# Two feed-forward layers of an eight-core Trainium2 kernel: the slice of 256 joined to a slice of 512

**Profiler page.** One profiled execution on the slowest core, in us unless ns is written; L12 is line 12 of the kernel. 1 busy time (PEld: TensorE's weight loads), 2 busy tenths in 40 slices (PEclk: granted clock), 3 DMA queues, 4 the chain that ended last, 5 costly groups with the idle time before them and its releaser, 6 DMA issues.

```text
span 1602.4 us, 23896 instructions; the slowest of 8 cores (1584.5 to 1602.4 us)
## 1 busy us (share of the span) xinstructions
PE 1479.8 (92%) x8572; PEld 724.3 (45%) x8572; DVE 752.6 (47%) x1266; ACT 446.2 (28%) x646; POOL 50.3 (3%) x106
## 2 busy tenths in 40 slices
PE   4889964899899999999998999999999999999995
PEld 1345563454343444444444445554344444444442
DVE  2443333466557453443556546545525261615356
ACT  3523343344210101111044544643010101010244
POOL 0000000000000000000000000000000000000000
PEclk9899985889999999999999999999999999999997
DMA  8357699901034021211202766552303040211013
GB/s 203 90 112 177 146 188 183 141 1 27 1 71 108 12 53 27 53 27 33 47 1 54 132 106 123 107 111 52 76 4 76 1 79 1 56 24 27 0 76 141
DMA packets 52222, 118.21 MB, mean 74 GB/s; under 512 B 6943, under 2 KB 34079, under 8 KB 44142
## 3 DMA queue, kind: packets, MB, share of 16 engines
q0 software_dynamic: 12672, 68.43, 23.9%
q1 hardware_dynamic: 39438, 48.27, 12.5%
HBM read 162.36 MB, written 24.44 MB: 117 GB/s over the span
## 4 chain that ended last, share of the span: by engine, by line
PE 79%; DMA 7%; DVE 5%; SPq 4%; issue 3%; ACT 3%; DVEq 0%; ACTq 0%; POOLq 0%
PE ps L372 64%; PE ps L399 5%; PE ps L549 4%; SPq L1519 3%; PE ps L384 2%; DMA csc<-STG 2%; DVE XT L1084 1%; PE ps L467 1%; DVE HT L973 1%; DMA CH<-csc 1%; DMA gsc<-GST 1%; DMA XT<-xt 1%; DMA RA<-w_pw 1%; PE ps L429 1%; ACT L740 1%
## 5 line engine op out<-in xcount | busy, mean ns | idle before, releaser
L372 PE MATMUL ps<-HT,RB 128*128 128x512 bf16 x3328 | 733.7, 381 | 4.4 <-DVE XT L1084 2.8
L372 PEld LDWEIGHTS ps<-HT,RB 128*128 128x128 bf16 x3328 | 323.2, 98 | 391.3 <-issue 12.9
L372 PE MATMUL ps<-HID,RB 128*128 128x512 bf16 (+1 forms) x1760 | 331.1, 344 | 19.5 <-DVE XT L1084 16.0
L1084 DVE TENSOR_TENSOR XT<-ps,XT 128x512 f32<-128x512 f32 (+1 forms) x480 | 267.6, 594 | 46.8 <-PE ps L372 46.5
L372 PEld LDWEIGHTS ps<-HID,RB 128*128 128x128 bf16 x1760 | 150.1, 98 | 197.4 <-issue 40.3
L1077 DVE TENSOR_TENSOR HID<-ps,SGB 128x512 bf16<-128x512 f32 (+1 forms) x110 | 64.1, 597 | 245.1 <-PE ps L372 222.0
L1077 DVE TENSOR_TENSOR HID<-ps,SG 128x512 bf16<-128x512 f32 (+1 forms) x110 | 64.0, 596 | 228.0 <-PE ps L372 198.8
L806 ACT ACTIVATE SGB<-ps 128x512 f32<-128x512 f32 (+1 forms) x110 | 57.1, 522 | 362.5 <-PE ps L372 361.4
L806 ACT ACTIVATE SG<-ps 128x512 f32<-128x512 f32 (+1 forms) x110 | 57.2, 522 | 354.2 <-PE ps L372 341.5
L399 PE MATMUL ps<-HT,RA 128*128 128x512 bf16 x512 | 122.8, 397 | 16.7 <-DMA RA<-w_pw 9.9
L732 ACT ACTIVATE HT<-XT 128x1024 bf16<-128x1024 f32 (+1 forms) x58 | 79.0, 1377 | 101.1 <-DVE XT L1084 48.1
(11 more groups left out here) (144 smaller groups left out, 867.1 us busy)
## 6 DMA issues: line engine op xcount, KB each, us to landing
RB<-w_in POOLq DMA_DIRECT2D x16, 1024.0 KB, 10.9
RB<-w_gate POOLq DMA_DIRECT2D x10, 1024.0 KB, 12.0
RB<-w_up POOLq DMA_DIRECT2D x10, 1024.0 KB, 7.6
RB<-w_down POOLq DMA_DIRECT2D x10, 1024.0 KB, 7.7
csc<-STG SPq DMA_DIRECT2D x16, 544.0 KB, 7.2
RB<-w_out POOLq DMA_DIRECT2D x8, 1024.0 KB, 13.1
y_p<-YF SPq DMA_DIRECT2D x8, 1024.0 KB, 3.9
XT<-xt SPq DMA_DIRECT2D x6, 1024.0 KB, 17.3
```

Of the source, the lines that this page charges most:

```text
L372: ins = pe.matmul(PS[b][:, :cols], w, x, start=(i == 0), stop=(i == len(pairs) - 1))
L1084: dve.tensor_tensor(out=xtile(t, m), in0=PS[banks.of[("dm", l, s, t, m)]][:, :w], in1=xtile(t, m), op=ALU.add).then_inc(*n.tick("xd", l, s ...
```

**Starting point.**

| | us |
|---|---|
| device time, median of 3 | 1606.98 (1604.29 to 1617.38) |
| the profiled execution | 1604.47 |
| span of its slowest core | 1602.4 |
| TensorE (PE) busy | 1479.8 (92%) |
| VectorE (DVE) busy | 752.6 (47%) |
| ScalarE (ACT) busy | 446.2 (28%) |
| PE share of the chain that ended last | 79% |
| DVE share of the chain that ended last | 5% |

**Reference program.**

```python
def _swiglu(h, w_gate, w_up, w_down):
    return (jax.nn.silu(h @ w_gate) * (h @ w_up)) @ w_down
...
        xp = xp + _swiglu(_rmsnorm(xp, ffn_norm_g[i]), ffn_w_gate[i], ffn_w_up[i], ffn_w_down[i])
        xs = xs + _swiglu(_rmsnorm(xs, ffn_norm_g[i]), ffn_w_gate[i], ffn_w_up[i], ffn_w_down[i])
```

**Change tried.** The tiles of the slice of 256 are joined to those of one slice of 512 in each layer (slice 3 of layer 0, slice 2 of layer 1), which gets six tiles. A layer then has five slices. The wide slice takes five ring blocks: gate and up of four tiles, one block with gate and up of two more, and two blocks for the third product. `HID` holds six tiles, and layer 1's SG buffers lie elsewhere. The first slice of layer 1 is now one of 512 and still goes token tile by token tile; the norm statistics of t = 3 and 4 stand behind its first token tile as before.

```diff
-FFN0 = [(0, 512), (2560, 256)] + [(512 * s, 512) for s in range(1, 5)]
-FFN1 = [(2560, 256)] + [(512 * s, 512) for s in range(5)]
+WIDE = [3, 2]
+LAST = 4
+
+
+def tiles_of(l, s):
+
+    return 6 if s == WIDE[l] else 4
+
...
+def slice_blocks(l, s):
+    if s == WIDE[l]:
+        return [("gate", l, s), ("up", l, s), ("gateup2", l, s), ("down", l, s), ("down2", l, s)]
+    return [("gate", l, s), ("up", l, s), ("down", l, s)]
...
+    for s in range(1, LAST):
+        out += [(0, s, j, t) for j in range(tiles_of(0, s)) for t in range(NT)]
+    out += [(0, LAST, j, t) for t in range(NT) for j in range(4)]
+    out += [(1, 0, j, t) for t in range(NT) for j in range(4)]
+    for s in range(1, LAST):
+        out += [(1, s, j, t) for j in range(tiles_of(1, s)) for t in range(NT)]
+    out += [(1, LAST, j, t) for t in range(NT) for j in range(4)]
...
-    SG1 = [at(f"SGB_{i}", [128, 512], F32, 57856 + 2048 * i) for i in range(2)]
-    HID = [at("HID0", [128, 4, TT], BF16, 45056), at("HID1", [128, 4, TT], BF16, 40960)]
+    SG1 = [at(f"SGB_{i}", [128, 512], F32, 96768 + 2048 * i) for i in range(2)]
+    HID = [at("HID0", [128, 6, TT], BF16, 45056), at("HID1", [128, 6, TT], BF16, 40960)]
...
+            product(("gm", l, s, j, t), [(gates[j][:, k, :], ht(t, k)) for k in range(8)], w)
+            product(("um", l, s, j, t), [(ups[j][:, k, :], ht(t, k)) for k in range(8)], w)
+
+        def down(l, s, t, downs):
             t0, w = TILES[t]
+            nj = len(downs)
             pe.wait_ge(*n.at("hid", l, s, nj - 1, t))
             for m in range(8):
-                product(("dm", l, s, t, m), [(wd[:, jj, m * 128:(m + 1) * 128], HID[l][:, jj, t0:t0 + w]) for jj in range(nj)], w)
+                product(("dm", l, s, t, m), [(downs[j][:, m * 128:(m + 1) * 128], HID[l][:, j, t0:t0 + w]) for j in range(nj)], w)
...
+
+            at_ = {k: BLOCK_AT[(k, l, s)] for k, _, _ in slice_blocks(l, s)}
+            gate, up, wd = view_kn(at_["gate"]), view_kn(at_["up"]), view_jn(at_["down"])
+            gates = [gate[:, :, j * 128:(j + 1) * 128] for j in range(4)]
+            ups = [up[:, :, j * 128:(j + 1) * 128] for j in range(4)]
+            downs = [wd[:, j, :] for j in range(4)]
+            if s != WIDE[l]:
+                return [at_["gate"], at_["up"]], [at_["down"]], gates, ups, downs
+            more = ring(at_["gateup2"])[:].rearrange("p (a k n) -> p a k n", a=2, k=8)
+            wd = view_jn(at_["down2"], 2)
+            for j in range(2):
+                gates.append(more[:, 0, :, j * 128:(j + 1) * 128])
+                ups.append(more[:, 1, :, j * 128:(j + 1) * 128])
+                downs.append(wd[:, j, :])
+            return [at_["gate"], at_["up"], at_["gateup2"]], [at_["down"], at_["down2"]], gates, ups, downs
...
+        def ffn_slice(l, s, site, tile_first=False, after_tile=None):
+            nj = tiles_of(l, s)
+            firsts, thirds, gates, ups, downs = slice_views(l, s)
+            ready(firsts[:2])
+            order = [(j, t) for t in range(NT) for j in range(nj)] if tile_first else [(j, t) for j in range(nj) for t in range(NT)]
+            for j, t in order:
+                if (j, t) == (4, 0):
+                    ready(firsts[2:])
+                gate_up(l, s, j, t, gates, ups, site)
+                if (l, s, j, t) == (0, 2, 1, 4):
                     row_sums()
-            n.mark(("done", ig), ("um", l, s, nj - 1, 4))
-            n.mark(("done", iu), ("um", l, s, nj - 1, 4))
-            pe.wait_ge(*n.at(*block_ready(idn)))
+                if tile_first and (j, t) == (nj - 1, 0):
+                    after_tile()
+                if (j, t) == (3, 4):
+                    over(firsts[:2], ("um", l, s, 3, 4))
+            over(firsts[2:], ("um", l, s, nj - 1, 4))
+            ready(thirds)
             for t in range(NT):
-                down(l, s, t, wd, nj)
-            n.mark(("done", idn), ("dm", l, s, 4, 7))
+                down(l, s, t, downs)
+            over(thirds, ("dm", l, s, 4, 7))
...
+        def last_f1_stats():
+            norm_stat("f1", 3)
+            norm_stat("f1", 4)
+
+        ffn_slice(1, 0, "f1", tile_first=True, after_tile=last_f1_stats)
+        for s in range(1, LAST):
             ffn_slice(1, s, "f1")
...
+                act.wait_ge(*n.at("sm", 4, 0, 1))
...
+            names = {"gate": w_gate, "up": w_up, "down": w_down}
+            if kind == "gateup2":
+                pool.dma_start(out=ring(i)[:, 0:2048], in_=w_gate[l][:, 8 * 2560:]).then_inc(*n.tickd("rbs%d" % slot, i, 0))
+                pool.dma_start(out=ring(i)[:, 2048:], in_=w_up[l][:, 8 * 2560:]).then_inc(*n.tickd("rbs%d" % slot, i))
+            elif kind == "down2":
+                pool.dma_start(out=ring(i)[:, 0:2048], in_=w_down[l][:, 8 * 2560:]).then_inc(*n.tickd("rbs%d" % slot, i))
+            elif kind in names:
+                c0 = 512 * s
+                pool.dma_start(out=ring(i)[:], in_=names[kind][l][:, 8 * c0:8 * c0 + 4096]).then_inc(*n.tickd("rbs%d" % slot, i))
```

**Outcome.** New time over old: 0.9877, so faster.

The kernel with the change took 1584.24 us (median of 5, 1578.64 to 1597.07). Its ratio to the kernel before is 0.9877, with a 95% interval of 0.9838 to 0.9916; applied to the 1606.98 us given ahead of the prediction, the ratio makes 1587.2 us. In later runs the kernel before had a median of 1600.81 us over 15 runs, so the first three were on the high side. Over the executions that are left, 12 of the later 15 of the kernel before and 4 of the kernel after, the mean span of the eight cores was 1589.2 us and 1575.8 us: the change is worth 13.4 us on a mean core.

The account below looks back on a forecast made before the run. TensorE was taken to bound the feed-forward layers, except VectorE in the narrow third products. Gains of 11.8, 1.7 and 0.6 us sum to 14 us, for 1593 us from 1606.98 us, range 1587 to 1600.

Parts of the forecast that it names:

- main point: Third product of the slice of 256: VectorE's additions, not TensorE, set the pace; in the wide slice they no longer do.
- 5.9 us for each narrow third product: Feed-forward layers, third product of the slice of 256: about 5.9 us come off in each layer, 11.8 us together.
- The estimate of 14.6 us for the pass: Narrow third product on TensorE alone: 64 matmuls in 13.98 us, 16 narrow ones in 0.6 us, about 14.6 us.
- The 0.28 us that the prediction added for each start saved: Feed-forward layers: one slice start less in each, with its wait of 0.28 us, gives 0.6 us.
- 16.0 us of idle time, nearly all in the two short slices: Third products: of 19.5 us idle, VectorE's additions ended 16.0 us, nearly all in the two short slices.
- 1.7 us of slower matmuls behind the narrow slice of layer 1: Slice after the short one in layer 1: 87.42 us against 85.74 us for as many matmuls, 1.7 us to win.
- VectorE's preparation of constants behind slice 1 of layer 0 stays, and its wait grows by what the clock gives back: Behind slice 1 of layer 0: the 3.56 us wait stays; the slower 15.41 us ahead may vanish, the wait growing equally.
- The sum of 14 us: Whole kernel: 11.8 us from narrow third products, 1.7 us from slower matmuls behind, 0.6 us from slice starts: 14 us.
- No wait from the loads: Weight loads: a slice of about 86 us hides them and the first block is freed early, so no wait is expected.
- the way that was feared: Wait in the ring of five: each layer's extra blocks 12 us late would undo the gain by 24 us, 1617 us.
- The time of 1593 us: Whole kernel with the change: 1593 us predicted, range 1587 to 1600 us.
- Faster by over 1%: Whole kernel: chance of 0.30, beside 0.66 for within 1% and 0.04 for slower by over 1%.

**Why the prediction was right, and where it was not.**

The prediction was right in its main point. It held that in the third product of the slice of 256 a block of outputs takes two matmuls (0.43 us) against one longer addition on VectorE, so that VectorE sets the pace, and that joining the two tiles to four others removes this. Additions that follow each other start 0.60 us apart, and so did the pairs of matmuls in that product. The main cause of the measured gain is just that: with the wide slice left as it is and only its third product split into four and two tiles again, the kernel took 0.999 of the time of before, and both feed-forward stretches went back to 315.6 and 398.2 us (before 315.6 and 398.0, with the change 309.0 and 389.7). With the six slices of before and only the additions of the narrow ones made short, it took 0.9919. With 40 more additions in each layer in places where VectorE idles, the two stretches stayed at 309.2 and 389.7 us, so VectorE's total load is not the cause.

- **5.9 us for each narrow third product.** The prediction took TensorE's own time for two tiles, 14.6 us, from the 20.5 us of the narrow product. It was 6.7 us: 20.5 us before, and 42.99 - 29.18 = 13.8 us for the two tiles within the wide one. The estimate of 14.6 us for the pass was 0.8 us high; the wide product carries no second start and end. The 0.28 us that the prediction added for each start saved was counted twice: that wait lies inside the 20.5 us.
- **16.0 us of idle time, nearly all in the two short slices.** The prediction read the idle time of third products that additions ended in this way. That step failed: only 2.66 us of it lay in each short product, 5.3 us together, and 10.7 us in the first slice of layer 0 and the last slices of both layers, where 10.8 us were left after the change. The rest of what the short products lost stood in no idle column. The sum did not use this reading.
- **1.7 us of slower matmuls behind the narrow slice of layer 1.** Right. 64 matmuls there took 15.66 us before at a granted clock of 0.89, 13.76 us with the change at 1.00 (62 of them recorded), and 15.66 us again with the product split.
- **VectorE's preparation of constants behind slice 1 of layer 0 stays, and its wait grows by what the clock gives back.** Right in sum, and only in part as forecast: the slice with the wait took 93.8 us before and 93.9 us after (means of eight cores). Ahead of the wait 1.65 us were won, as the granted clock there went from 0.90 to 1.00. The wait took back 0.66 us of them, 4.22 us in place of 3.56, and the matmuls behind the wait, which the prediction did not consider, 0.67 us: 16.33 us at a clock of 0.85 in place of 15.66 us at 0.89.
- **The sum of 14 us.** The two feed-forward stretches gave 14.9 us. Against this stand the 2.0 us that the stretch between them lost, which leaves 12.9 us in the profiled executions. Over 12 executions before and 4 after a mean core gained 13.4 us, from 1589.2 to 1575.8 us, a ratio of 0.992 and just above the measured interval of 0.9838 to 0.9916 for the slowest core. The slowest core gained 15.9 us; the 2.5 us between the two come from how far apart the cores lay, and nothing in the prediction accounts for them.
- **No wait from the loads.** This step failed, though not in the way that was feared. No weight block came late. But while the first gate and up blocks of layer 1 were loaded, TensorE stood idle within the spatial products for 0.55 to 2.5 us on six of eight cores and then had a lower granted clock on four of them (0.94 on three and 0.89 on one over 30 us, before 1.00). With these two loads issued 13.6 and 6.2 us later the stretch took 306.0 to 306.3 us on all cores, against 308.3 us in the mean and 311.4 us at worst. These blocks are now of 1 MB where they had been half as large, but that their size counts is not shown: the wait came only where a 16 KB packet of the instruction queue had ended at most 1.53 us earlier, and in the kernel with the third product in two passes, with the same large blocks in flight, that packet came over 7 us earlier and TensorE did not stop.
- **The time of 1593 us.** It was taken from 1606.98 us, the median of three runs that lay high (later 1600.81 us over 15 runs). The measured ratio of 0.9877 makes 1587.2 us of that level, at the very end of the stated range of 1587 to 1600; the measured median of 1584.24 us lies below it. The term that missed is this starting level more than the sum. Faster by over 1%, as the ratio has it, was given a chance of 0.30, and within 1% one of 0.66. In the profiled executions 3.5 us of the difference come from ahead of slice 1, where both kernels do the same work.

The Trainium skill's page "VectorE: DVE Perf Modes", in the section "The TRN2 errata — SBUF-src ops pay a fixed extra latency per instruction", gives (N+151)/0.96 ns for an fp32 `tensor_tensor` over N elements. That is 691 ns for 512 and 291 ns for 128, and the traces agree with 689 ns in the mean of the 512-column additions to `XT` and 292 ns for those of 128 columns. This is how long one addition is recorded, not the pace: additions of 512 columns that follow each other start every 0.598 us here. By that pace three matmuls (0.65 us) should just cover an addition; this is an estimate from the starts, and no run here has a slice of three tiles.

**What to carry to other kernels.**

When a product is cut into slices over its contraction, each slice pays the full pass of the accumulating engine, so ask of the thinnest slice whether its matmuls for a block still last longer than the block's addition. Take for the addition the distance between starts and not the recorded length. Here two matmuls (0.43 us) did not cover 0.60 us, and four (0.86 us) did; merging the thin slice into another was worth 6.7 us each, while the same additions put where VectorE idles cost nothing. The matmuls behind a product at VectorE's pace can be slower too: here the first 64 took 15.66 us in place of 13.98, at a granted clock of 0.89. And look at what moved in time: a load can cost TensorE time far from the product that it feeds.

**What was not expected of the hardware.**

TensorE can stop within a run of matmuls whose inputs lie in SBUF and that no semaphore holds. On core 6 it stood for 2.46 us in 10 us with a DMA share of 1.01, and the granted clock of these 10 us was 0.81; the kernel with later loads, DMA share 0.17 in its window, had neither. On all 12 cores that stopped, in two kernels, it was ahead of the same matmul, and this one started 1.25 to 1.53 us after a 16 KB packet of the instruction queue had ended; on the 32 cores of the other four kernels and the four left of these two the packet had ended at least 2.5 us earlier. The instruction queue moved 1.20 MB in 73 packets in every kernel here, that is 16 KB each.

The Trainium skill, page "Runtime: NRT & Kernel Launch", section "Instruction fetch mechanics", says that each engine's sequencer fetches its instructions in 16 KiB blocks through a DMA queue of its own, and calls the cost of a block boundary mostly hidden. The packets agree in size. If the wait is this fetch, its cost was hidden on the 36 cores where the packet ended in time, and was 0.55 to 2.46 us on the 12 where it did not.
